# Low parts of queries and keys on GpSimd, x loaded in heads and rests, and a new order of all engines up to the second feed-forward panel

**Profiler page.** How to read it: one execution, slowest core, us unless ns; L and a number is a source line. 1 busy time by engine, 2 the same in 40 slices (tenths; PEclk the granted TensorE clock), 3 DMA queues, 4 the chain that set the end, 5 groups by cost and what they waited for, 6 DMA issues and landing times.

```text
span 339.6 us, 5902 instructions; the slowest of 8 cores (336.3 to 339.6 us)
## 1 busy us (share of the span) xinstructions
PE 326.5 (96%) x2182; PEld 307.2 (90%) x2182; DVE 254.2 (75%) x458; ACT 221.4 (65%) x424; POOL 27.7 (8%) x35
## 2 busy tenths in 40 slices
PE   5999999999999999889999899999999999999995
PEld 4788788888999988789999899999999999999995
DVE  1795386888777998984577898888888887667652
ACT  3892487897778688855466876666766666545430
POOL 3000001000012900712000000000000000000000
PEclk9699999999999999997899999999999999999999
DMA  7994732563233345229255486766666677666600
GB/s 172 306 315 110 224 125 85 173 196 112 75 126 130 113 118 162 65 69 339 90 195 186 168 287 230 237 220 221 235 222 219 229 216 243 235 200 237 192 12 24
DMA packets 21067, 60.40 MB, mean 178 GB/s; under 512 B 2368, under 2 KB 4928, under 8 KB 21040
## 3 DMA queue, kind: packets, MB, share of 16 engines
q1 hardware_dynamic: 21040, 60.04, 54.9%
HBM read 59.22 MB, written 0.81 MB: 177 GB/s over the span
## 4 chain that ended last, share of the span: by engine, by line
PE 83%; DVE 6%; ACT 4%; DMA 3%; issue 2%; SPq 0%; DVEq 0%; ACTq 0%
PE bank L1764 31%; PE bank L1765 14%; PE bank L380 9%; PE bank L382 9%; PE bank L381 9%; PE bank L1503 3%; PE bank L1485 2%; DMA w_raw<-panels 2%; PE bank L1517 2%; DMA small<-smalls 2%; DVE probs L1081 1%; PE bank L1573 1%; ACT probs L678 1%; DVE q L1028 1%; PE bank L1580 1%
## 5 line engine op out<-in xcount | busy, mean ns | idle before, releaser
L1036 DVE TENSOR_TENSOR w_lo<-w_raw,w_hi 128x1024 fp32r<-128x1024 f32 (+1 forms) x88 | 107.0, 1217 | 24.1 <-ACT w_hi L610 23.0
L610 ACT ACTIVATE w_hi<-w_raw 128x1024 fp32r<-128x1024 f32 (+1 forms) x89 | 93.5, 1052 | 27.0 <-PE bank L1765 20.4
L1764 PE MATMUL bank<-x_hl,w_hi 128*128 128x396 f32 x352 | 103.6, 365 | 1.3 <-DVE w_lo L1036 1.3
L1765 PE MATMUL bank<-x_hl,w_lo 128*128 128x198 f32 x352 | 89.6, 254 | 0.0
L1764 PEld LDWEIGHTS bank<-x_hl,w_hi 128*128 128x128 f32 x352 | 66.2, 188 | 1.5 <-DVE w_lo L1036 1.5
L1765 PEld LDWEIGHTS bank<-x_hl,w_lo 128*128 128x128 f32 x352 | 67.4, 191 | 0.0
L1764 PE MATMUL bank<-hidden_hl,w_hi 128*128 128x396 f32 x176 | 51.5, 363 | 0.0
L1765 PE MATMUL bank<-hidden_hl,w_lo 128*128 128x198 f32 x176 | 44.7, 254 | 0.0
L380 PE MATMUL bank<-xh,w_hi 128*128 128x198 f32 (+3 forms) x128 | 43.0, 336 | 0.0
L382 PE MATMUL bank<-xh,w_lo 128*128 128x198 f32 (+3 forms) x128 | 40.1, 313 | 0.0
L381 PE MATMUL bank<-xl,w_hi 128*128 128x198 f32 (+3 forms) x128 | 40.1, 313 | 0.0
(11 more groups left out here) (132 smaller groups left out, 552.9 us busy)
## 6 DMA issues: line engine op xcount, KB each, us to landing
w_raw<-panels SPq DMA_DIRECT2D x91, 512.0 KB, 4.8
x_raw<-x_win SPq DMA_DIRECT2D x7, 416.0 KB, 10.6
bias<-table_a SPq DMA_DIRECT2D x8, 200.0 KB
bias<-table_b SPq DMA_DIRECT2D x8, 200.0 KB
bias<-table_a SPq DMA_DIRECT2D x8, 196.0 KB
bias<-table_b SPq DMA_DIRECT2D x8, 196.0 KB
x_res<-x_win SPq DMA_DIRECT2D x1, 792.0 KB, 5.7
y_out<-y_sb SPq DMA_DIRECT2D x8, 99.0 KB, 2.8
```

The costliest lines, as they stand in the source:

```text
L610: act.activation(hi_lo(p)[0][:, cols], raw(p)[:, cols], ACT.Copy).then_inc(w_hi_done, 1)
L1036: dve.tensor_tensor(lo[:, cols], raw(p)[:, cols], f32(hi[:, cols]), ALU.subtract).then_inc(w_lo_dve, 1)
L1764: pe.matmul(out, w[0], hl.rearrange("p a q -> p (a q)"), start=start, stop=False, skip_group_check=True)
L1765: return pe.matmul(out[:, 0:NQ], w[1], hl[:, 0, :], start=False, stop=stop, skip_group_check=True)
```

**Starting point.**

| what | before |
|---|---|
| profiled execution, its own time | 341.51 us |
| its span, slowest core (core 3) | 339.6 us |
| TensorE busy, share of the span | 326.5 us, 96% |
| VectorE / ScalarE / GpSimd busy | 254.2 / 221.4 / 27.7 us |
| gains (`small`) issued, landed | 1.65, 7.14 us |
| `xl` of the first 512 slots, VectorE L1050 | starts 7.98, 0.71 us |
| first real matmul | 8.82 us |
| `mixl` subtraction L1127 at 143.13, another at 146.64 | 2.50, 0.35 us |
| GpSimd's cast and subtraction at 138.35 to 145.41 | 1.04, 2.40, 1.18, 2.34 us |

**Task.**

```python
h = _rmsnorm(x, norm1_g)
qa, ka, va, qb, kb, vb = jnp.split(h @ w_in, SPLITS, axis=-1)
qa, ka, qb, kb = (per-head _rmsnorm with its gain)
oa = _neighbourhood_attn(qa, ka, va, rpb_a)      # 8 x 16 window on a 64-wide grid, meta keys seen
ob = _windowed_gqa(qb, kb, vb, t5_table, sink_b) # +-128 window, 2 key heads for 8 query heads
mix = jnp.concatenate([_rmsnorm(oa, outn_a_g), _rmsnorm(ob, outn_b_g)], axis=-1)
x = x + mix @ w_out
h = _rmsnorm(x, norm2_g)
x = x + (jax.nn.silu(h @ w_gate) * (h @ w_up)) @ w_down
```

**Patch.**

`step_low` moves from VectorE to GpSimd, for queries of both groups and keys of group A (the keys of group B were there already). The loads, high parts and low parts of x, which came as slots 512 to 831 of chunk 0 and whole chunks of 832, come as heads (slots 0 to 511) and rests; the squares of x are separate entries of the lists. The gains are loaded from ScalarE's queue. The products of chunk 0 start in two halves and with the high part of x. The lists of all engines up to the second gate and up panels are written anew; the operations in them are otherwise the same.

```diff
 @blk.gpsimd
+            def step_low(s_):
+                kind, j = PROJ[s_]
+                pool.wait_ge(part_hi, PART[s_] + 1)
+                x = step_views(squares, s_, kind)
+                for e in range(2):
+                    own, other = own_half(e), other_half(e)
+                    if kind == "ka":
+                        k = keys_of(kind, j, e)
+                        op = pool.tensor_tensor(k[other, :], x[own, :], f32(k[own, :]), ALU.subtract)
+                    else:
+                        g = 0 if kind == "qa" else 1
+                        i = HEADS * g + 2 * j + e
+                        op = pool.tensor_tensor(q2[low_half(g, 2 * j + e), i, :], x[own, :], f32(q1[own, i, :]),
+                                               ALU.subtract)
+                op.then_inc(part_lo, 1)
...
-            for s_ in range(KB_STEP):
-                if PROJ[s_][0] in ("qa", "qb"):
-                    query_copies(s_)
-            key_parts()
-            pool.wait_ge(kb_lo, 2)
-            weight_hi(OUT0)
-            weight_lo(OUT0)
-            pool.wait_ge(w_lo_pool, 1)
-            for s_ in range(VB_STEP + 1, len(PROJ)):
-                query_copies(s_)
-            pool.wait_ge(q_copied, queries_before(LAST_Q))
-            for p in range(OUT0 + 1, OUT0 + W_LONG):
-                if high_by_pool(p):
-                    weight_hi(p)
-                weight_lo(p)
+            step_low(0)
+            pool.wait_ge(part_lo, 1)
+            query_copies(1)
...
+            step_low(10)
+            pool.wait_ge(part_lo, 11)
+            key_parts()
+            pool.wait_ge(kb_lo, 2)
+            weight_hi(OUT0 + 1)
+            pool.wait_ge(w_hi_pool, 2)
+            weight_lo(OUT0)
+            pool.wait_ge(w_lo_pool, 1)
+            weight_lo(OUT0 + 1)
+            pool.wait_ge(w_lo_pool, 2)
+            query_copies(13)
+            pool.wait_ge(q_copied, 8)
+            step_low(13)
+            pool.wait_ge(part_lo, 12)
+            weight_hi(OUT0 + 2)
+            pool.wait_ge(w_hi_pool, 3)
+            weight_lo(OUT0 + 2)
+            pool.wait_ge(w_lo_pool, 3)
+            weight_lo(OUT0 + 3)
 @blk.sync
-                sp.dma_start(small[:, :], smalls).then_inc(small_in, 16)
-                panel_load(0)
-                x_load(1)
-                x_load(0)
-                x_load(2)
-                panel_load(1)
+            panel_load(0)
+            head_load(1)
+            panel_load(1)
+            head_load(2)
+            rest_load(0)
+            head_load(3)
+            rest_load(1)
 @blk.scalar
+            act.dma_start(small[:, :], smalls).then_inc(small_in, 16)
 @blk.tensor
-            for k in range(KT):
-                if k == 0:
-                    pe.wait_ge(half_lo, 1)
-                    pe.wait_ge(head_lo, 1)
+            w0 = [w[:, 0:HALF_D] for w in (w_hi[0], w_lo[0])]
+            for i in range(2):
+                pe.wait_ge(half_lo if i == 0 else head_hi, i + 1)
+                if i == 0:
+                    pe.wait_ge(head_hi, 1)
+                for t in (2 * i, 2 * i + 1):
+                    for w in w0:
+                        pe.matmul(one(t)[:, :], xh[:, 0, P * t:P * t + P], w, start=w is w0[0], stop=False,
+                                  skip_group_check=True)
+                pe.wait_ge(head_lo, i + 1)
+                for t in (2 * i, 2 * i + 1):
+                    pe.matmul(one(t)[:, :], xl[:, 0, P * t:P * t + P], w0[0], start=False, stop=False,
+                              skip_group_check=True)
...
-            for f in range(1, NF):
+            gate_or_up("gate", 0, range(4, 8))
+            gate_or_up("gate", 1, range(0, 1))
+            gate_or_up("up", 0, range(5, 8))
+            second_sums()
+            gate_or_up("gate", 1, range(1, 5))
+            gate_or_up("up", 1, range(0, 3))
...
+            for f in range(2, NF):
                 gate_or_up("gate", f, range(KT))
-                if f == 1:
-                    pe.wait_ge(x1_summed, 2)
```

More of the change, by code:

```diff
@@ L462, in vb_parts, with head_pieces, head_count @@
             return src, vb[:, t, :, :], rs_tok[:, CHUNKS + t:CHUNKS + t + 1]
+        EARLY_FFN = 12
+        HEAD, REST = slice(0, X_HEAD), slice(X_HEAD, SLOTS)
+        def head_pieces(k):
+            return [slice(0, X_HEAD // 2), slice(X_HEAD // 2, X_HEAD)] if k == 0 else [HEAD]
+        def head_count(k):
+            return k + 2 if k else 1
         blk = ctx.enter_context(nc.Block())
@@ new lines, in _ @@
+            half_load()
+            head_load(0)
+            panel_load(0)
[5 more added lines that the diff above has]
+            rest_load(1)
+            head_load(4)
+            panel_load(2)
+            rest_load(2)
+            panel_load(3)
+            head_load(5)
+            rest_load(3)
+            head_load(6)
+            panel_load(STEP0)
+            rest_load(4)
+            head_load(7)
@@ new lines, in _ @@
+            rest_load(5)
+            rest_load(6)
+            rest_load(7)
+            panel_load(STEP0 + 1)
+            const_load()
+            panel_load(STEP0 + 2)
+            bias_load(0)
+            bias_load(1)
+            panel_load(STEP0 + 3)
+            bias_load(2)
+            panel_load(STEP0 + 4)
+            panel_load(STEP0 + 5)
+            bias_load(3)
+            bias_load(4)
+            panel_load(STEP0 + 6)
+            panel_load(STEP0 + 7)
+            panel_load(STEP0 + 8)
@@ new lines, in _ @@
+            panel_load(STEP0 + 9)
+            bias_load(5)
+            bias_load(6)
+            panel_load(STEP0 + 10)
+            panel_load(STEP0 + 11)
+            bias_load(7)
+            bias_load(8)
+            panel_load(STEP0 + 12)
+            bias_load(9)
+            bias_load(10)
+            panel_load(STEP0 + 13)
+            panel_load(OUT0)
+            bias_load(11)
+            bias_load(12)
+            bias_load(13)
+            bias_load(14)
+            bias_load(15)
@@ new lines, in _ @@
+            bias_load(16)
+            bias_load(17)
+            bias_load(18)
+            panel_load(OUT0 + 1)
+            bias_load(19)
+            bias_load(20)
+            bias_load(21)
+            bias_load(22)
+            bias_load(23)
+            bias_load(24)
+            panel_load(OUT0 + 2)
+            select_load()
+            bias_load(25)
+            bias_load(26)
+            bias_load(27)
+            bias_load(28)
+            bias_load(29)
+            bias_load(30)
@@ new lines, in _ @@
+            bias_load(31)
+            panel_load(OUT0 + 3)
+            panel_load(OUT0 + 4)
+            panel_load(OUT0 + 5)
+            panel_load(OUT0 + 6)
+            residual_load()
+            panel_load(OUT0 + 7)
+            panel_load(FFN0)
+            panel_load(FFN0 + 1)
+            panel_load(FFN0 + 2)
+            panel_load(FFN0 + 3)
+            panel_load(FFN0 + 4)
+            panel_load(FFN0 + 5)
+            panel_load(FFN0 + 6)
+            panel_load(FFN0 + 7)
+            panel_load(FFN0 + 8)
@@ L545, in _ @@
+            panel_load(FFN0 + 9)
+            panel_load(FFN0 + 10)
+            panel_load(FFN0 + 11)
+            for p in range(FFN0 + EARLY_FFN, len(PANELS)):
+                panel_load(p)
+            for c in range(KT):
+                sp.wait_ge(y_done, c + 1)
+                sp.dma_start(y_out[:, c, :], y_sb[:, c, :]).then_inc(stored, 16)
+            sp.wait_ge(stored, 16 * KT)
         @blk.gpsimd
@@ L749, in group_high, with x1_high, x1_square, second_root @@
                 act.activation(mixh[:, c, :], mix_of(c), ACT.Copy).then_inc(mix_hi, 1)
+            def x1_high(c):
+                act.wait_ge(x1_done, c // 2 + 1)
+                act.activation(x1_hl[:, c, 0, :], x1[:, c, :], ACT.Copy, scale=g2[:, c:c + 1]).then_inc(x1_hi, 1)
+            def x1_square(b):
+                act.wait_ge(x1_done, b + 1)
+                act.activation(x1_sq[:, 2 * b:2 * b + 2, :], x1[:, 2 * b:2 * b + 2, :], ACT.Square
+                               ).then_inc(x1_squared, 1)
+            def second_root():
+                act.wait_ge(ms2_done, 1)
+                act.activation(rs2[:, :], rs2[:, :], ACT.Ln).then_inc(rs2_root, 1)
+                act.wait_ge(rs2_root, 1)
+                act.activation(rs2[:, :], rs2[:, :], ACT.Exp, scale=-0.5).then_inc(rs2_done, 1)
+            act.dma_start(small[:, :], smalls).then_inc(small_in, 16)
+            act.preload_act_table_set("natural_log_exp_and_others")
+            first_half_hi()
+            head_high(0, 0)
+            weight_hi(0)
+            head_high(0, 1)
+            head_high(1)
+            weight_hi(1)
+            head_high(2)
+            x_square(0)
+            head_high(3)
+            rest_high(0)
+            x_square(1)
+            head_high(4)
+            rest_high(1)
+            weight_hi(2)
+            x_square(2)
+            weight_hi(3)
+            rest_high(2)
+            head_high(5)
+            rest_high(3)
```

(302 more changed lines are left out.)

704 lines of the change are left out of this document (266 added, 438 removed).

**Outcome.** Faster: a run takes 2.7% less time than it did.

The changed kernel took 333.98 us (median, 332.31 to 334.73) against 343.0 us for the kernel before: the ratio is 0.973, interval 0.9687 to 0.9773, or 9.0 us less. I had forecast 338.0 us with 334.5 as the lowest; the direction was right and the gain was 1.7 times the forecast one.

What follows compares the result with a forecast made beforehand. TensorE, busy 96% of the span, was taken as the bound, with only idle time and lower-clock stretches to win. 1.2 + 2.0 + 1.5 + 1.3 - 0.8 = 5.2 us took 343.1 to about 338.0 us, between 334.5 and 341.8.

Steps and rivals of the forecast that it cites:

- Waits: TensorE's waits: 2.0 us back at the mixed output's split, 1.5 us around the second norm and panel 1.
- The clock: Half-speed stretch near 157 to 164 us on seven of eight cores: half of 3 us lost may return, 1.3 us.
- The start: Before the first real matmul: gains on their own queue and first four products without x's low part gain 1.2 us.
- GpSimd's cost: Low parts moved ahead of the scores, some 18 us on GpSimd; 0.8 us taken off for new waits.
- the strongest way to the other side: GpSimd's and VectorE's subtractions stretch each other, scores come late, attention gains 7 us of waits: 345 us; slower 0.09.

**Why the forecast had the right sign and too small a gain.**

The forecast was a sum: 1.2 us for an earlier start, 2.0 us for the wait behind the subtraction of the mixed output, 1.5 us for the order around the second norm and small waits, 1.3 us for the clock, less 0.8 us for GpSimd's new work: 5.2 us. Measured were 9.0 us (ratio 0.973, interval 0.9687 to 0.9773).

**The main cause.** TensorE was the bound before and stayed it; its list of matmuls takes 145.5 and 145.4 us behind the second feed-forward panels. What shrank most is the stretch from its first real matmul to the first gate matmul, from 168.9 to 162.1 us (median of the cores). TensorE's idle time in it fell from 4.3 to 0.3 us, and its time at the lower clock from 100 us on fell from 6.8 to 3.4 us, which is 1.7 us of work; about 1.1 us is a remainder that no gap explains. With 1.4 us in the first two feed-forward panels and 0.6 us of earlier start these make 8.8 us for the median core of the profiled executions; the timed kernels differ by 9.0 us. The longest idle time, 2.5 us, came from two engines' subtractions meeting: VectorE's took 2.50 us instead of 0.35 while GpSimd's 2.34 us one ran. With only GpSimd's second cast and subtraction of weights moved ahead, the kernel before took 338.94 us against 342.17 (ratio 0.9901). With the whole change but all low parts on VectorE the two engines met elsewhere, at the last pair of query heads (3.42 us for two subtractions), and the kernel took 340.1 us (0.9924); with only that pair's low parts on GpSimd it took 333.23 us against 341.57 (0.9761), which is the change's whole gain within the intervals. So the order of the lists with that one low part on GpSimd makes the gain. VectorE's relief by the other 22 subtractions adds at most about 1.4 us; the low parts moved alone gave nothing (342.29 against 342.17 us).

**"Waits" (3.5 us for 2.0 + 1.5): the step that failed.** I priced each wait in the list as its own length and gave the attention lists nothing beyond those. In the traces 4.0 us of idle time are gone before the first gate matmul and 1.4 us in the first two feed-forward panels (11.42 to 10.00 us): 5.4 us for my 3.5, and the remainder of 1.1 us had no term at all. The 4.0 us are the 2.5 us wait, 0.7 us for a sum of output halves, late behind another VectorE subtraction that took 2.31 us beside one of GpSimd, and smaller gaps. The moved pair of weight operations alone gave 3.4 us where I counted 2.0, because the half-speed stretch behind the wait went with it (next paragraph). New start, moved pair and new feed-forward order together gave only 4.4 us (0.9872). The new attention lists, with the low part of the last pair of query heads on GpSimd, gave some 3.8 us more (0.9761). Which of their entries do it stays open.

**"The clock" (1.3 us).** The size was near, but the stretch that I had named stayed, so that was luck. I expected the one near 157 to 164 us to shrink, and my 3 us lost there were the profiled core's alone (their half is 1.5 us, not 1.3). In the kernel before, six cores had two stretches of 3.4 us at half speed: one from 144 to 146 us on, right behind the 2.5 us wait, and one from 158 to 159 us on. The profiled core had 6.8 us at the later place alone, and another core only the early stretch. In the changed kernel every core has one stretch of 3.4 us, beginning 18 to 19 us ahead of the first gate matmul, as the later one did before on those six. The early one is gone, which is worth 1.7 us. That it belongs to the wait is borne out by the other traces. In the three kernels that keep that wait (before, low parts moved alone, new start alone; 1.6 us on one core, 2.5 us on the others) a half-speed stretch begins between 141 and 147 us on 22 of 24 cores. In four kernels without a long wait there (the changed one, the moved pair, the three parts together, the low part of the last pair of query heads alone on GpSimd) none begins between 135 and 149 us on any of 32 cores. The price of such a wait varies: with all low parts on VectorE, the 2.6 us wait on every core was followed by 3.4 us at the lower clock on five and 6.8 us on three, and five cores had a further stretch later. At the median that is 10.2 us at half speed against 3.4 us without the wait, so about 3.4 us lost on top of the 2.6. What causes the stretch that stayed isn't settled. The Trainium skill, "TensorE: Matmul & The Clock Gate", Part 1, has the idle array at 1.2 GHz and the busy one at 2.4 GHz. The stretches behind a wait agree with it; the one that stayed doesn't by these records, as TensorE was busy all the time for 12 us ahead of it (core 1, 140 to 152 us).

**"The start" (1.2 us).** About 2.0 us when tried alone (0.9943, 0.9914 to 0.9972). My reason was that the gains' transfer would no longer stand third in SyncE's queue. That is only partly how it went: what begins the work is the landing of the first half panel, and that moves by microseconds from core to core. In the profiled execution of the changed kernel ScalarE's first cast began at 8.82 us on core 4 and at 3.59 us on core 7, and VectorE had the gains at 9.00 and 3.78 us, though they were issued at 0.74 us on both; before, the cast began at 3.57 to 5.79 us on the eight cores. The slowest core began later than before (10.23 against 8.82 us for its first matmul), so this execution shows no gain from the start on that core; the timed runs of the start alone do. Whether the new queue makes some landings later isn't shown: in the five traces with the new start the first cast began at 6.9 us or later on 8 of 40 cores, in the three with the old one on none of 24 (6.37 us at the latest), but each is a single execution.

**"GpSimd's cost" (0.8 us against).** The sizes were near: 0.63 us for a query and 1.41 us for a key, 21.2 us in all where I had 18. No wait came of it in the changed kernel, and VectorE's weight subtractions kept their 1.22 us. With the low parts moved and nothing else the kernel took 342.29 against 342.17 us. Under the old lists the moved low parts did cost TensorE a wait: 1.0 us before scores on six of eight cores, while the 0.7 us wait went. The danger that I named as the strongest way to the other side, subtractions that stretch each other, is real, but the move puts the pieces on one engine, where they take turns by the list.

**What to carry to other kernels.**

Where GpSimd runs long subtractions or casts in SBUF, look in the trace for VectorE instructions with two SBUF inputs that take several times their median: the order of GpSimd's list, or one small operation given to GpSimd, was worth more here than 15 us taken off VectorE. Follow each such instruction to the wait that it causes on the engine that is the bound: the three in the kernel before stand ahead of waits of 2.5 and 0.7 us, and one of them of none in the list. Where TensorE is the bound, price a stall at its length and the half-speed stretch that followed it here (1.7 us of work at the least, on nearly every core), not at its length alone. Gains of parts overlap and hide one another: try the parts together before you add them.

**What the runs showed of the hardware.**

A pair of subtractions of 64x198 on VectorE instead of GpSimd cost 5.6 us: a stall of 2.6 us, and 10.2 us instead of 3.4 us at the 1.2 GHz level (median of the cores). On the profiled core the clock was at 2.4 GHz before the stall and fell during it. VectorE subtractions with two SBUF inputs took 2.3 to 2.5 us instead of 0.35 beside a GpSimd subtraction of 2.34 to 2.40 us. The first transfer of 256 KB, issued at 0.74 us on every core, was waited for until 3.59 us on one core and 8.82 us on another of the same execution.
